# Sums of squares of the own tokens from a second, token-major load instead of from the transposed tiles

**Profile.** The page is one execution under the profiler, slowest core; times in us unless marked ns, Lnnn a source line. Parts: engine busy times, 40 slices in busy tenths (PEclk is TensorE's granted clock), DMA queues, the critical chain, the costliest instruction groups (busy, mean ns, idle before and its releaser), DMA issues.

```text
span 335.4 us, 5050 instructions; the slowest of 8 cores (332.4 to 335.4 us)
## 1 busy us (share of the span) xinstructions
PE 322.5 (96%) x1926; PEld 286.4 (85%) x1926; DVE 238.8 (71%) x333; ACT 187.1 (56%) x339; POOL 61.1 (18%) x62
## 2 busy tenths in 40 slices
PE   7999979999999999999999999999999999999990
PEld 5888858888889899999999989888888888888990
DVE  1777999658999797784796859987965476465411
ACT  4678974662763867454727475854653564445312
POOL 4000793400000020311284302000000030110300
PEclk9999999999999999999999999999999999999997
DMA  7999887063658665453343534758677657754044
GB/s 195 285 332 347 275 235 240 0 193 122 160 198 240 213 192 193 139 176 126 127 146 129 169 125 133 215 154 280 212 202 232 212 180 252 236 189 140 2 125 125
DMA packets 20056, 62.42 MB, mean 186 GB/s; under 512 B 2752, under 2 KB 3520, under 8 KB 19904
## 3 DMA queue, kind: packets, MB, share of 16 engines
q1 hardware_dynamic: 19888, 62.10, 59.5%
q10 hardware_dynamic: 144, 0.01, 0.0%
HBM read 60.00 MB, written 2.10 MB: 185 GB/s over the span
## 4 chain that ended last, share of the span: by engine, by line
PE 86%; DVE 5%; issue 3%; DMA 2%; ACT 1%; SPq 0%; ACTq 0%; POOLq 0%; POOL 0%; DVEq 0%
PE ps L1188 18%; PE ps L1087 15%; PE ps L1089 15%; PE ps L1088 15%; PE ps L1189 9%; DVE wl L791 2%; DMA raw<-in_weights 2%; DVE act L796 1%; PE ps L1150 1%; PE ps L1151 1%; PE ps L1292 1%; PE ps L1303 1%; PE ps L1305 1%; PE ps L1176 1%; PE ps L1291 1%
## 5 line engine op out<-in xcount | busy, mean ns | idle before, releaser
L791 DVE TENSOR_TENSOR wl<-raw,wh 128x1024 fp32r<-128x1024 f32 x71 | 93.9, 1330 | 37.1 <-ACT wh L535 36.9
L535 ACT ACTIVATE wh<-raw 128x1024 fp32r<-128x1024 f32 (+1 forms) x77 | 78.2, 1025 | 49.4 <-DMA raw<-in_weights 28.9
L1188 PE MATMUL ps<-act,wh 128*128 128x512 f32 x256 | 90.7, 397 | 0.0
L1189 PE MATMUL ps<-act,wl 128*128 128x256 f32 x256 | 72.0, 281 | 0.0
L1188 PEld LDWEIGHTS ps<-act,wh 128*128 128x128 f32 x256 | 48.1, 188 | 10.7 <-issue 0.2
L1189 PEld LDWEIGHTS ps<-act,wl 128*128 128x128 f32 x256 | 48.3, 189 | 0.0
L1087 PE MATMUL ps<-act,wl 128*128 128x258 f32 (+3 forms) x128 | 36.8, 288 | 0.0
L1089 PE MATMUL ps<-act,wh 128*128 128x258 f32 (+3 forms) x128 | 36.5, 285 | 0.0
L1088 PE MATMUL ps<-act,wh 128*128 128x258 f32 (+3 forms) x128 | 36.3, 284 | 0.0
L791 DVE TENSOR_TENSOR xw_l<-raw,xw_h 128x1024 fp32r<-128x1024 f32 x16 | 19.6, 1225 | 14.6 <-ACT xw_h L535 14.3
L535 ACT ACTIVATE xw_h<-raw 128x1024 fp32r<-128x1024 f32 x16 | 17.0, 1061 | 17.4 <-DMA raw<-in_weights 17.4
(11 more groups left out here) (183 smaller groups left out, 637.7 us busy)
## 6 DMA issues: line engine op xcount, KB each, us to landing
raw<-in_weights SPq DMA_DIRECT2D x87, 512.0 KB, 4.4
h<-in_weights SPq DMA_DIRECT2D x11, 512.0 KB, 12.3
h<-in_x_own SPq DMA_DIRECT2D x4, 512.0 KB, 5.8
out<-h SPq DMA_DIRECT2D x8, 256.0 KB, 3.9
raw<-in_weights SPq DMA_DIRECT2D x6, 256.0 KB, 5.8
xt<-in_x_t SPq DMA_DIRECT2D x6, 256.0 KB, 14.8
halo_t<-in_x_halo_t SPq DMA_DIRECT2D x4, 256.0 KB, 14.1
fg<-in_fgain SPq DMA_DIRECT2D x1, 1024.0 KB, 8.3
```

Of the source, the lines that this page charges most:

```text
L535: return nc.scalar.activation(dst, src, ACT.Copy, scale=scale)
L791: tt(split_slot(n, wl, xw_l), raw_buf(n), split_slot(n, wh, xw_h).bitcast(F32), ALU.subtract).then_inc(w_low, 1)
L1188: mm(ps[:, bank, :], w_h, act[:, k, :, NEAR:COLS], start=k == 0, stop=False)
L1189: return mm(ps[:, bank, 0:TOK], w_l, act_h[:, k, NEAR:COLS], start=False, stop=k == KT - 1)
```

**Timings so far.**

| what | value |
|---|---|
| time, median of 3 runs | 338.29 us (337.21 to 338.97) |
| the profiled execution: its time, its span | 337.21 us, 335.4 us |
| busy over the span: TensorE, VectorE, ScalarE, GpSimd | 322.5, 238.8, 187.1, 61.1 us |
| TensorE busy from 34 to 42, 42 to 48, 48 to 52, 52 to 84 us | 8.00, 4.22, 3.64, 32.00 us |
| GpSimd busy from 34 to 42, 42 to 48, 48 to 52 us | 6.73, 5.76, 3.51 us |
| share of DMA from 25 to 31, 34 to 42, 42 to 48, 48 to 52 us | 0.99, 0.86, 0.90, 0.58 |
| VectorE, low part of two own tiles (L796), at 27.09 and at 38.98 us | 0.88 and 2.96 us |
| ScalarE, high part of unit 24 | from 74.64 us, 1.06 us |
| granted TensorE clock of the cores | 0.990 to 0.993 |

**Computes.**

```python
def rms_norm(x, g):
    xf = x.astype(jnp.float32)
    r = lax.rsqrt(jnp.mean(xf * xf, axis=-1, keepdims=True) + EPS)
    return (xf * r).astype(x.dtype) * g

h = jnp.concatenate([meta, x], axis=1)
hn = rms_norm(h, norm_gain[i])
proj = hn @ w_in[i]                        # 2048 x 4352, q | k | v | g_attn | u_pool | g_pool
q, k, v, g_attn, u_pool, g_pool = jnp.split(proj, splits, axis=-1)
q = rope(q.reshape(B, L, N_HEADS, HEAD_DIM), pos)
k = rope(k.reshape(B, L, N_KV_HEADS, HEAD_DIM), pos)
a = swa_sink_attention(q, k, v, attn_sinks[i])
p = multiscale_pool(u_pool, pool_w[i], pool_scale[i])
mix = jnp.concatenate([a * jax.nn.silu(g_attn), p * jax.nn.silu(g_pool)], axis=-1)
h = h + mix @ w_out[i]
out = rms_norm(h, final_norm_gain)
```

**Patch.** The own tokens' rows (128 x 2048 for each of two token tiles) are loaded again, token by token, into the memory of `xt` once its tiles are used. ScalarE squares them with a row sum, which gives the mean squares of the own tokens per partition; the squares, additions and ones-matmuls of the transposed own tiles are gone, those of the halo stay. The root is taken one unit later, and with it its transposes, the key table and V; the table's and V's transposes use other banks. The query transposes (`Q_AT`) and the rotation of the queries (`ROTATE_AT`) stay where they were.

```diff
-TABLE_BANKS = (1, 6)
+TABLE_BANKS = (4, 6)
...
-SQUARES_AT = [6 + i for i in range(KT // 2)]
+OWN_AT = (KV_UNITS * 4 + 2, KV_UNITS * 4 + 3)
+SQUARES_AT = tuple(n - 2 for n in OWN_AT)
 ROTATE_AT = (AT["q", 0, Q_UNITS - 1] + 2, AT["q", 1, Q_UNITS - 1] + 2)
-RSTD_AT = AT_Q1 + 2
-RSTD_ROW_AT = AT_Q1 + 4
+HALO_SUM_AT = AT_Q1 + 2
+RSTD_ROW_AT = AT_Q1 + 5
 KEYS_AT = AT_Q1 + 2
-TABLE_AT = AT_Q1 + 5
-V_AT = AT_Q1 + 6
+TABLE_AT = AT_Q1 + 6
+V_AT = AT_Q1 + 7
 K_AT = AT_Q1 + 11
 Q_AT = (AT_Q1 + 8, AT_Q1 + 13)
...
+                if n in OWN_AT:
+
+                    sp.wait_ge(x_lo, KT)
+                    t = OWN_AT.index(n)
+                    sp.dma_start(x_rows[:, t, :], x_own[t]).then_inc(own_in, 16)
...
-            for done, (rows, i) in enumerate(SUM_ORDER):
-
-                if done:
-                    pool.wait_ge(x_sums, done)
-                if rows == "own":
-                    pool.wait_ge(x_sq_act, i + 1)
-                    first = xt[:, 0:2, :] if i == 1 else sq_sum[:]
-                    nc.gpsimd.tensor_tensor(sq_sum[:], first, xt[:, 2 * i:2 * i + 2, :], ALU.add).then_inc(x_sums, 1)
...
-            pool.wait_ge(x_ms, 1)
+            pool.wait_ge(x_ms, 2)
...
-                act.wait_ge(x_lo, 2 * i + 2)
-                here = xt[:, 2 * i:2 * i + 2, :]
-                nc.scalar.activation(here, here, ACT.Square).then_inc(x_sq_act, 1)
+            def own_squares(t):
+
+                act.wait_ge(own_in, 16 * (t + 1))
+                here = x_rows[:, t, :]
+                nc.scalar.activation(here, here, ACT.Square, accum_out=own_sq[:, t:t + 1]).then_inc(own_done, 1)
...
-                if n == RSTD_AT + 2:
+                if n == RSTD_ROW_AT + 1:
                     queries_high(0)
...
+                tsc(nrm[:, 0, 0:1], ps[:, 6, 0:1], 1.0 / D, EPS, ALU.mult, ALU.add).then_inc(x_ms, 1)
+                dve.wait_ge(own_done, TILES)
+                tsc(nrm[:, 0, 1:1 + TILES], own_sq[:], 1.0 / D, EPS, ALU.mult, ALU.add).then_inc(x_ms, 1)
...
-                if n == RSTD_AT + 1:
+                if n == RSTD_ROW_AT - 1:
                     mean_squares()
...
-                if n == RSTD_AT + 3:
+                if n == RSTD_ROW_AT + 2:
                     queries_low(0)
...
-                if i == 0 and m == 1:
-                    pe.wait_ge(v_lo, 2)
...
-                for t in range(TILES):
-                    for s in range(2):
-                        last = mm(ps[:, 6, ts(1 + t, 2)], sq_sum[:, s, ts(t, P)], ones[:, 0:2], start=s == 0, stop=s == 1)
```

More of the change, by code:

```diff
@@ L188 @@
 POOLED_HIGH_AT = [POOLED_AT[j] if j < 4 else max(POOLED_AT[j], PW_AT[0] + 1) for j in range(U_TILES)]
-SUM_ORDER = (("own", 1), ("halo", 1), ("own", 2), ("own", 3), ("own", 4), ("halo", 2), ("own", 5), ("own", 6),
-             ("own", 7), ("halo", 3))
-X_SUMS = len(SUM_ORDER)
+X_SUMS = HALO_STEPS - 1
 H_AT = [UNITS // 4 + 4 * i for i in range(2 * TILES)]
@@ L245, in build @@
         region = ExitStack()
-        sq = sb("sq", [P, 2, TOK], where=region)
-        sq_sum = sb("sq_sum", [P, 2, TOK], where=region)
+        wide = sb("wide", [P, 1 + TILES, P], where=region)
         halo_sum = sb("halo_sum", [P, HALO_STEP, HALO], where=region)
@@ L300, in build @@
         nrm = sb("nrm", [P, 2, 1 + TILES])
+        own_sq = sb("own_sq", [P, TILES])
         fin = sb("fin", [P, TILES, PARTS + 4])
@@ L316, in build @@
         x_sums, x_ms, rstd_ready = sem("x_sums"), sem("x_ms"), sem("rstd_ready")
-        x_sq_act, rstd_wide, rstd_tp, rstd_ev = sem("x_sq_act"), sem("rstd_wide"), sem("rstd_tp"), sem("rstd_ev")
+        own_in, own_done, rstd_wide, rstd_tp, rstd_ev = sem("own_in"), sem("own_done"), sem("rstd_wide"), sem("rstd_tp"), sem("rstd_ev")
         q_evac, q_chain, q_rot, q_hi, q_lo, q_tp, q_ev_a, q_ev_v = (
@@ L335, in build @@
             sem("f_sum"), sem("f_base"), sem("f_ms"), sem("f_r"), sem("out_a"), sem("out_v"), sem("stored"))
-        rstd_b = sq[:].rearrange("p s c -> p (s c)")[:, 0:(1 + TILES) * P].rearrange("p (t c) -> p t c", c=P)
+        x_rows = xt[:].rearrange("p k c -> p (k c)").rearrange("p (t d) -> p t d", t=TILES)
         def out_bank(c, t):
@@ L447, in _ @@
                 nc.gpsimd.memset(z[:].bitcast(F32), 0.0).then_inc(zeroed, 1)
-            for done, (rows, i) in enumerate(SUM_ORDER):
-                if done:
-                    pool.wait_ge(x_sums, done)
-                if rows == "own":
-                    pool.wait_ge(x_sq_act, i + 1)
-                    first = xt[:, 0:2, :] if i == 1 else sq_sum[:]
-                    nc.gpsimd.tensor_tensor(sq_sum[:], first, xt[:, 2 * i:2 * i + 2, :], ALU.add).then_inc(x_sums, 1)
[L457 to L461, removed]
+            for i in range(1, HALO_STEPS):
+                if i > 1:
+                    pool.wait_ge(x_sums, i - 1)
+                pool.wait_ge(halo_sq, i + 1)
+                first = halo_t[:, 0:HALO_STEP, :] if i == 1 else halo_sum[:]
+                nc.gpsimd.tensor_tensor(halo_sum[:], first, halo_t[:, ts(i, HALO_STEP), :], ALU.add).then_inc(x_sums, 1)
             pool.wait_ge(zeroed, 1)
-            pool.wait_ge(x_ms, 1)
+            pool.wait_ge(x_ms, 2)
             nc.gpsimd.tensor_tensor(nrm[:, 1, :], nrm[:, 0, :], half_c[:], ALU.pow).then_inc(rstd_ready, 1)
             pool.wait_ge(rstd_ready, 1)
-            nc.gpsimd.tensor_copy(rstd_b, nrm[:, 1, :].unsqueeze(2).broadcast_to([P, 1 + TILES, P])
+            nc.gpsimd.tensor_copy(wide[:], nrm[:, 1, :].unsqueeze(2).broadcast_to([P, 1 + TILES, P])
                                   ).then_inc(rstd_wide, 1)
@@ L567, in halo_squares @@
                 nc.scalar.activation(here, here, ACT.Square).then_inc(halo_sq, 1)
-            def squares(i):
-                act.wait_ge(x_lo, 2 * i + 2)
-                here = xt[:, 2 * i:2 * i + 2, :]
-                nc.scalar.activation(here, here, ACT.Square).then_inc(x_sq_act, 1)
+            def own_squares(t):
+                act.wait_ge(own_in, 16 * (t + 1))
+                here = x_rows[:, t, :]
+                nc.scalar.activation(here, here, ACT.Square, accum_out=own_sq[:, t:t + 1]).then_inc(own_done, 1)
             def group_done(n, t, earlier):
@@ L620, in values_high @@
                 act.wait_ge(v_tp, 1)
-                copy(v_blocks(v_h[:]), ps[:, 4, :].rearrange("p (w v d) -> p w v d", w=WINDOWS, v=KVH)
+                copy(v_blocks(v_h[:]), ps[:, 7, :].rearrange("p (w v d) -> p w v d", w=WINDOWS, v=KVH)
                      ).then_inc(v_hi, 1)
                 for r in (0, 32):
-                    copy(meta_v(vm, r), heads(ps[0:META, 1, 0:KVH * DH], KVH)).then_inc(v_hi, 1)
+                    copy(meta_v(vm, r), heads(ps[0:META, 5, 0:KVH * DH], KVH)).then_inc(v_hi, 1)
             def keys_high():
@@ L715, in _ @@
                 if n in SQUARES_AT:
-                    squares(SQUARES_AT.index(n))
+                    own_squares(SQUARES_AT.index(n))
                 if n == AT["q", 0, Q_UNITS - 1] + 1:
@@ L806, in mean_squares @@
                 dve.wait_ge(x_sums, X_SUMS + 1)
-                tsc(nrm[:, 0, :], ps[:, 6, 0:2 * (1 + TILES)].rearrange("p (t s) -> p t s", s=2)[:, :, 0], 1.0 / D, EPS,
-                    ALU.mult, ALU.add).then_inc(x_ms, 1)
+                tsc(nrm[:, 0, 0:1], ps[:, 6, 0:1], 1.0 / D, EPS, ALU.mult, ALU.add).then_inc(x_ms, 1)
+                dve.wait_ge(own_done, TILES)
+                tsc(nrm[:, 0, 1:1 + TILES], own_sq[:], 1.0 / D, EPS, ALU.mult, ALU.add).then_inc(x_ms, 1)
             def rotate_queries(g):
@@ L865, in values_low @@
                 dve.wait_ge(v_hi, 3)
-                tt(v_blocks(v_l[:]), ps[:, 4, :].rearrange("p (w v d) -> p w v d", w=WINDOWS, v=KVH),
+                tt(v_blocks(v_l[:]), ps[:, 7, :].rearrange("p (w v d) -> p w v d", w=WINDOWS, v=KVH),
                    v_blocks(v_h[:]).bitcast(F32), ALU.subtract).then_inc(v_lo, 1)
-                tt(meta_v(vm, 64), heads(ps[0:META, 1, 0:KVH * DH], KVH), meta_v(vm, 0).bitcast(F32), ALU.subtract
+                tt(meta_v(vm, 64), heads(ps[0:META, 5, 0:KVH * DH], KVH), meta_v(vm, 0).bitcast(F32), ALU.subtract
                    ).then_inc(v_lo, 1)
@@ L1211, in feature_unit, with halo_sums @@
                 last.then_inc(unit_done, 1)
-            def sums_of_squares():
+            def halo_sums():
                 pe.wait_ge(zeroed, 3)
@@ L1217, in sums_of_squares @@
                 for s in range(HALO_STEP):
-                    mm(ps[:, 6, 0:2], halo_sum[:, s, :], ones[:, 0:2], start=s == 0, stop=s == HALO_STEP - 1)
-                for t in range(TILES):
-                    for s in range(2):
-                        last = mm(ps[:, 6, ts(1 + t, 2)], sq_sum[:, s, ts(t, P)], ones[:, 0:2], start=s == 0, stop=s == 1)
+                    last = mm(ps[:, 6, 0:2], halo_sum[:, s, :], ones[:, 0:2], start=s == 0, stop=s == HALO_STEP - 1)
                 last.then_inc(x_sums, 1)
@@ L1246, in queries @@
                     pe.wait_ge(v_lo, 2)
+                    pe.wait_ge(k_table_ready, 4)
```

(13 more changed lines are left out.)

**Predicted.** The prediction took TensorE to bound the kernel, busy for 322.5 of 335.4 us. From 338.3 us it subtracted 3.2 us saved and added a 3.0 us new pause: 338.1 us, range 336.3 to 339.9 us.

**After the run.** The edit cost 0.7% of the run time.

The kernel became slower: 340.03 us (339.82 to 340.48) against 337.62 us of the kernel before in the same comparison, ratio 1.007, 95% interval 1.0048 to 1.0093.

The account below looks back on a forecast made before the run.

Parts of the forecast that it names:

- The new pause: Ahead of the query transposes behind unit 22: TensorE ready at 81.2 us, VectorE's low part of V at 84.2 us; 3.0 us added.
- the early pause of 2.12 us: At the last key/value unit, TensorE waits for VectorE's low half; expected to vanish, within the 3.2 us saved.
- a small pause of 0.2 us: At 43 us, expected to vanish with GpSimd's seven additions of own squares; within the 3.2 us saved.
- The contention behind that pause: VectorE at half to a third speed while GpSimd adds own squares: two low parts took 2.96 us, 0.88 us earlier.
- the clock behind the pause: Behind the new pause at the query transposes: the prediction has no clock term, only the 3.0 us pause.
- The matmuls with ones over the own sums: Up to the next unit, these TensorE matmuls go: about 0.9 us, within the 3.2 us saved.
- The root of the mean squares: Ready 0.7 us before its transposes, so no wait; missing them was the strongest way to slower, 340.5 us.
- The second load: 2 MB arriving while DMA is full, but behind the weights needed first; own rows over 2 us late would delay the root.

**Why the prediction was wrong.**

The main cause: the change moved V one unit later, VectorE then reached V's low part behind four other pieces of work (a weight split, the rotation of the second query half, the low part of the first, the evacuation of a gate), and TensorE waited for it ahead of the query transposes, 3.0 us on six of the eight cores and 3.2 and 4.4 us on the others; behind that pause the granted clock fell. With the move made alone, without the second load, the kernel took 341.81 us against 337.0. With the change complete and only VectorE's order altered, so that V's low part came ahead of the rotation and the evacuation, it took 337.1 us.

The forecast started from 338.3 us, 0.7 us above what the kernel before took when it was timed beside the change (337.62 us), so part of its distance to the measured 340.03 us is hidden. By the change itself, it said 0.2 us faster, and 2.4 us slower was measured.

- **The new pause, forecast as 3.0 us, was right.** The forecast summed VectorE's pieces from the profile before: split, rotation, low part of the queries, evacuation, low part of V. They came in that order, and the pause was 2.99 us on most cores. The core that was slowest in the profiled run waited 4.4 us, because the raw weights of unit 24 landed late: the chain of work that ended last passes there through a transfer of 6.13 us, up to 72.49 us. Why it landed late on that core alone is open.
- **The step that failed: the early pause of 2.12 us was counted as time saved, from one core.** The forecast took TensorE's wait for VectorE's split of the last key/value unit from the profile of core 0 and subtracted it, with a small pause of 0.2 us beside it. But the other seven cores of that same execution did not wait for that split. Here are spans and TensorE's waits in the kernel before, of core 0 and then of core 6, the second slowest:

```profile
core 0: 335.4 us, clock 0.993
PE ps L1150 <- DVE wl L791: 2.1, 1, 2.1
PE ps L1366 <- POOL ones L444: 1.1, 1, 1.1
PE ps L1176 <- ACT wh L535: 0.9, 1, 0.9
```

```profile
core 6: 334.8 us, clock 0.990
PE ps L1176 <- ACT wh L535: 1.4, 1, 1.4
PE ps L1366 <- POOL ones L444: 1.1, 1, 1.1
```

The time is that of the slowest of eight cores. By an estimate from these spans, core 0 without its pause would have been at 333.3 us, with core 6 still at 334.8 us: the span would have fallen by 0.6 us, not by the 2.3 us of both pauses. Measured, the part up to the halo sums (the matmuls with ones over the halo tokens, at 58 to 60 us) was 0.4 us shorter on average, and 0.1 us on the seven cores that had not waited. With only VectorE's order altered in the changed kernel, no core had the early pause, and the kernel took 337.1 us against 337.0 us.

- **The contention behind that pause was read rightly, as far as the runs go.** VectorE's low parts of two own tiles took 0.88 us alone and 2.96 us beside GpSimd's additions; after the change seven of the additions were gone. Waits for that split stood on 1 of 8 cores in the kernel before and (1.7 us) on 1 of 8 with the move alone, which keeps the additions. None stood on the 24 cores of the three kernels without them (the change, the change with VectorE's order altered, the change with extra matmuls in the pause). The Trainium skill's page "SBUF — State Buffer", section "SBUF: two separate sides", says that a VectorE operation with two inputs in SBUF and a GpSimd operation that reads SBUF lock one another out of a shared port; these rows agree with it.
- **The second step that failed: the clock behind the pause was put at nothing.** The forecast charged the new pause and nothing behind it. The granted clock averaged 0.72 from 76 to 86 us on one core and 0.83 on six of them, where it had been 1.00, and the 16 transposes went from 1.47 us to up to 2.24 us. Between the transposes of the first and those of the second query half that made 1.2 to 2.7 us on seven cores (16.6 to 18.1 us for 15.4 us) and nothing on the eighth. With matmuls in the place of the pause the clock stayed at 1.00 and the kernel lost 1.4 us to the kernel before instead of 2.4 us, at the same start of the transposes. By a rough estimate the two failed steps make up the miss of 2.6 us: 1.7 us of early pause (2.3 less 0.6) and 1.0 us of clock. The Trainium skill's page "TensorE: Matmul & The Clock Gate", section "What's actually happening", says that "the default state is throttled, and activity releases the throttle"; the run with the filled pause agrees with it.
- **The matmuls with ones over the own sums, counted as 0.9 us saved, were right**: the way from the halo sums to the transposes grew by 2.3 us with a mean pause of 3.2 us. **The root of the mean squares was in time**, too: it was forecast 0.7 us ahead of its transposes, and GpSimd's copy of it ended at 66.6 us, the transposes came at 67.7 us (core 1). The second load cost TensorE nothing that the landmarks show.

Sum by what was measured, means of the eight cores: 3.2 us of pause, 1.4 us of clock, less 0.9 us of matmuls, less 0.4 us at the start and 0.4 us behind, makes 2.9 us; the mean span grew by 3.0 us (337.0 less 334.0). The times, which are those of the slowest cores, differ by 2.4 us.

**What to carry to other kernels.**

Before a wait in a profile is counted as saved, look whether every core has it: where the slowest core makes the time, a pause that one core has is worth only its distance to the next core. When work moves by one step in the program of one engine, list what each engine that follows does ahead of it; here, after the move by one unit, 6 us of VectorE's work (rotation, queries' low part, evacuation) stood between a weight split and what TensorE waited for. Charge a pause of TensorE of this size (3 us) with what the clock takes behind it, here 1.4 us on average. Where the pause cannot be avoided, matmuls whose result is not used can fill it: here they won back about 1.0 us, by two comparisons whose intervals overlap.

**What had not been expected of the hardware.**

A pause of 3.0 us did not always bring the clock down. Of 16 cores with such a pause (3.0 us, on one 3.2 and on one 4.4), eight in the change and eight with the move alone, 14 had a granted clock of 0.72 to 0.91 from 76 to 86 us, and two had 1.00. What the two did otherwise the runs do not show. The early pause of 2.12 us on one core of the kernel before was followed by 1.00 as well. What the fall cost came in two sizes at nearly the same pause: 1.2 to 1.6 us on eleven cores and 2.5 to 2.7 us on three (the way between the two query transposes, less the 15.4 us that it takes at full clock). The core that had paused longest, 4.4 us, lost 1.2 us, as little as any whose clock fell.
